# Transposing attention probabilities by DMA instead of by identity matmuls, in a hybrid conformer and attention block

**Profiler page.** One profiled execution on the slowest core, in us unless ns is written; L12 is line 12 of the kernel. 1 busy time (PEld: TensorE's weight loads), 2 busy tenths in 40 slices (PEclk: granted clock), 3 DMA queues, 4 the chain that ended last, 5 costly groups with the idle time before them and its releaser, 6 DMA issues.

```text
span 1975.3 us, 32707 instructions; the slowest of 8 cores (1962.7 to 1975.3 us)
## 1 busy us (share of the span) xinstructions
PE 1853.7 (94%) x10928; PEld 967.9 (49%) x10928; DVE 1088.5 (55%) x2413; ACT 825.2 (42%) x1702; POOL 112.3 (6%) x206
## 2 busy tenths in 40 slices
PE   8999997677689999999999999999999999999997
PEld 5555556543344544444454444444444444444443
DVE  6566665565545636563765466555646663653432
ACT  6454441245533445443445444443444453433210
POOL 1000000000000000000000000000000000000000
PEclk9999996688889999999999999999999999999999
DMA  8568644884028977323622362344235322522542
GB/s 188 117 169 215 174 116 148 275 225 143 6 37 209 210 156 237 110 86 107 213 96 89 114 213 91 102 144 165 86 102 186 129 85 99 174 106 97 192 144 102
DMA packets 78610, 279.32 MB, mean 141 GB/s; under 512 B 7574, under 2 KB 41928, under 8 KB 59111
## 3 DMA queue, kind: packets, MB, share of 16 engines
q1 hardware_dynamic: 72959, 244.34, 36.4%
q0 software_dynamic: 4768, 31.66, 9.8%
q10 hardware_dynamic: 720, 1.23, 0.2%
HBM read 254.25 MB, written 65.10 MB: 162 GB/s over the span
## 4 chain that ended last, share of the span: by engine, by line
PE 84%; DVE 5%; issue 3%; DMA 3%; ACT 3%; POOL 0%; DVEq 0%; SPq 0%; ACTq 0%; POOLq 0%
PE pair L671 14%; PE pair L644 14%; PE pair L655 14%; PE pair L401 9%; PE pair L550 6%; PE pair L536 5%; PE pair L514 3%; PE pair L516 3%; PE pair L522 2%; PE pair L479 2%; PE pair L490 2%; DVE small L1047 2%; PE pair L464 2%; PE pair L384 2%; ACT arena L822 1%
## 5 line engine op out<-in xcount | busy, mean ns | idle before, releaser
L644 PE MATMUL pair<-arena 128*128 128x512 bf16 x1408 | 332.6, 379 | 1.6 <-DVE arena L1132 1.6
L655 PE MATMUL pair<-arena 128*128 128x512 bf16 x1408 | 332.6, 379 | 0.0
L671 PE MATMUL pair<-arena 128*128 128x512 bf16 x1408 | 322.5, 379 | 0.0
L1047 DVE TENSOR_REDUCE small<-pair 128x1 f32<-128x384 f32 (+1 forms) x256 | 128.7, 544 | 190.2 <-PE pair L467 189.9
L780 ACT ACTIVATE arena<-pair,small 128x384 bf16<-128x384 f32 (+1 forms) x256 | 144.2, 568 | 210.3 <-DVE small L1051 209.9
L1091 DVE TENSOR_TENSOR arena<-pair,arena 128x512 f32<-128x512 f32 x192 | 128.4, 688 | 169.4 <-PE pair L516 92.2
L816 ACT ACTIVATE arena<-arena 128x1024 bf16<-128x1024 f32 x87 | 92.3, 1061 | 303.1 <-DVE arena L1091 285.6
L893 ACT ACTIVATE arena<-pair 128x512 f32<-128x512 f32 x176 | 105.2, 598 | 271.6 <-PE pair L644 229.0
L401 PE MATMUL pair<-arena 128*128 128x512 bf16 (+1 forms) x1024 | 214.5, 354 | 0.0
L644 PEld LDWEIGHTS pair<-arena 128*128 128x128 bf16 x1408 | 135.7, 98 | 156.1 <-issue 1.7
L671 PEld LDWEIGHTS pair<-arena 128*128 128x128 bf16 x1408 | 134.7, 98 | 150.1 <-issue 1.2
(11 more groups left out here) (116 smaller groups left out, 2159.4 us busy)
## 6 DMA issues: line engine op xcount, KB each, us to landing
arena<-s_gu SPq DMA_DIRECT2D x77, 1024.0 KB, 4.9
arena<-x SPq DMA_DIRECT2D x64, 512.0 KB, 6.8
arena<-s_wd SPq DMA_DIRECT2D x28, 1024.0 KB, 4.8
out<-arena SPq DMA_DIRECT2D x32, 512.0 KB, 4.4
arena<-w_gate_up POOLq DMA_DIRECT2D x11, 1024.0 KB, 10.9
s_gu<-arena SPq DMA_DIRECT2D x11, 1024.0 KB, 9.9
arena<-s_wd SPq DMA_DIRECT2D x14, 768.0 KB, 4.1
s_y<-arena SPq DMA_DIRECT2D x4, 2058.0 KB
```

The lines of the kernel that those rows point to most:

```text
L644: i = pe.matmul(bank[2 * (c % 2)][:], w4[:, 0, k, (c % 2) * P:(c % 2 + 1) * P], hTf[:, k, :], start=(k == 0), stop=(k == KC - 1))
L655: i = pe.matmul(bank[2 * (c % 2) + 1][:], w4[:, 1, k, (c % 2) * P:(c % 2 + 1) * P], hTf[:, k, :], start=(k == 0), stop=(k == KC - 1))
L671: i = pe.matmul(bank[t][:], actT[:, c, t * P:(t + 1) * P], w3[:, c - c0, :], start=(c == 0), stop=(c == NFC - 1))
L1047: i = dve.tensor_reduce(a[:, 0, hh:hh + 1], at["sc", n, pp, h2][:, 0:w1], AX.X, ALU.max)
```

**Timings so far.**

| what | value |
|---|---|
| time, median of 3 runs | 1978.82 us (1978.26 to 1979.84) |
| profiled execution, its own time | 1976.37 us |
| its span, slowest core | 1975.3 us |
| spans of the 8 cores | 1962.7 to 1975.3 us |
| TensorE busy with matmuls | 1853.7 us (94%) |
| VectorE, ScalarE, GpSimd busy | 1088.5, 825.2, 112.3 us |
| chain that ended last: TensorE | 84% |
| chain: DMA; VectorE; ScalarE; issue | 3%; 5%; 3%; 3% |
| TensorE busy in the window 1120 to 1270 us | 148.41 of 150.00 us, granted clock 1.00 |
| DMA share in the same window | 0.39 |

**Computes.**

```python
# x: (4096, 1024) for each core; mem: (256, 1024)
u = rms_norm(x) @ W_in + b_in
conv = silu(layer_norm(depthwise_conv31(glu(u))))
# local attention: 32 blocks of 128 queries, 8 heads of 64,
# keys of the block before, the block itself and the block after
p = softmax_with_sink(q @ k.T / 8, band |i - j| <= 128)     # 128 x 384 per head
x = x + concat(conv, p @ v) @ W_out + b_out
# memory attention: 4 heads of 256, 256 memory tokens
pm = softmax(rms_norm(x) @ w_q @ km.T / 16)                 # 128 x 256 per head
x = x + (pm @ vm) @ w_o
# channel mixer, 2816 hidden channels
x = x + (silu(h @ w_gate) * (h @ w_up)) @ w_down            # h = rms_norm(x)
out = rms_norm(x)
```

**Modification.** Local attention blocks from 6 on (`NLP`) and memory attention tiles from 4 on (`NMP`) no longer transpose on TensorE. SyncE issues one DMA that transposes the whole `Pt` (128 x 3072 bf16) into `PTd`, which lies over the three `PTt` buffers, and one that transposes `Pm` (128 x 1024 bf16) into `PmT`. The copies of ScalarE for them go too. In the slots, the transpose of the local attention is issued at 9 (it stood at 10) and its product stands at 14 in place of 12; that of the memory attention is issued at 10 (it stood at 11) and its product stands at 15 in place of 13. The load of `qkv` moves from slot 13 to 15. The next exponentials wait for the DMA that reads the probabilities. Two set-up waits are merged into one.

```diff
+    PTd = view(181.625, BF16, 24, P)
...
+    NLP = 6
+    NMP = 4
...
-    KW = dict(out=0, r1=1, sq=2, var=3, xn=4, tr=4, cp=5, sc=6, mx=7, ex=9, nm=9, pt=11, pc=11, mo=13, r2=14)
+    KW = dict(out=0, r1=1, sq=2, var=3, xn=4, tr=4, cp=5, sc=6, mx=7, ex=9, nm=9, pt=10, pc=11, mo=15, r2=16)
...
     AW = dict(sc=(2, 3, 5, 6), ex=(3, 4, 6, 7), dx=8, nm=8, pt=10, pc=10, pv=12, po=12, ld=13)
+    AD = dict(sc=(2, 3, 5, 6), ex=(3, 4, 6, 7), dx=8, nm=8, pt=9, pc=None, pv=14, po=14, ld=15)
...
-            wpe.wait_ge(s_cp, tr_of(n + 1))
+            if n < NLP:
+                wpe.wait_ge(s_cp, tr_of(n + 1))
+            else:
+                wpe.wait_ge(d_pt, 16 * (n - NLP + 1))
...
+                pt = PTt[s_][:, 4 * h2:4 * h2 + 4, :] if n < NLP else PTd[:, 3 * h2 + s_:3 * h2 + s_ + 19:6, :]
+                i = pe.matmul(o, qkv[:, s_, 768 + 64 * h2:768 + 64 * h2 + P], pt,
...
-            if k == A["pt"]:
+            if k == A["pt"] and n < NLP:
                 for i in range(len(blocks(n))):
                     p_trans(n, i)
...
-            wpe.wait_ge(m_cp, n + 1)
+            if n < NMP:
+                wpe.wait_ge(m_cp, n + 1)
+            else:
+                wpe.wait_ge(d_mp, 16 * (n - NMP + 1))
...
-            wact.wait_ge(s_tr, tr_of(n))
+            wact.wait_ge(s_tr, tr_of(min(n, NLP)))
+            if n > NLP:
+                wact.wait_ge(d_pt, 16 * (n - NLP))
...
+        def p_turn(n):
+            wsp.wait_ge(s_nrm, n + 1)
+            wsp.wait_ge(s_pv, n)
+            sp.dma_start_transpose(out=PTd, in_=Pt.rearrange("p a b -> p (a b)")).then_inc(d_pt, 16)
+
+        def m_turn(n):
+            wsp.wait_ge(m_nrm, n + 1)
+            wsp.wait_ge(m_mm, 2 * n)
+            sp.dma_start_transpose(out=PmT, in_=Pm.rearrange("p a b -> p (a b)")).then_inc(d_mp, 16)
...
+                for n, k in win_chain(w, hb):
+                    if k == KW["pt"]:
+                        m_turn(n)
                 for n, k in win_att(w, hb):
-                    if k == AW["ld"] and n + 2 < NB:
+                    if k == AD["pt"]:
+                        p_turn(n)
+                    if k == AD["ld"] and n + 2 < NB:
                         qkv_load(n + 2)
```

More of the change, by code:

```diff
@@ L227, in build_program @@
     d_out = [sem("d_out%d" % k) for k in range(NXR)]
-    c_set, c_zer, c_wh, c_vec, c_pad = sem("c_set"), sem("c_zer"), sem("c_wh"), sem("c_vec"), sem("c_pad")
+    c_zer, c_wh, c_vec, c_pad = sem("c_zer"), sem("c_wh"), sem("c_vec"), sem("c_pad")
     tz, tz_dve, tz_act = sem("tz"), sem("tz_dve"), sem("tz_act")
@@ L244, in build_program @@
         sem(n) for n in ("s_sc", "s_max", "s_neg", "s_exp", "s_d1", "s_dx", "s_da", "s_rec", "s_nrm", "s_tr", "s_cp", "s_pv", "s_o"))
+    d_pt, d_mp = sem("d_pt"), sem("d_mp")
     o_mm, o_add = sem("o_mm"), sem("o_add")
@@ L489, in pv @@
             for x, (s_, h2) in enumerate(pairs):
-                i = pe.matmul(o, qkv[:, s_, 768 + 64 * h2:768 + 64 * h2 + P], PTt[s_][:, 4 * h2:4 * h2 + 4, :],
+                pt = PTt[s_][:, 4 * h2:4 * h2 + 4, :] if n < NLP else PTd[:, 3 * h2 + s_:3 * h2 + s_ + 19:6, :]
+                i = pe.matmul(o, qkv[:, s_, 768 + 64 * h2:768 + 64 * h2 + P], pt,
                               start=(x == 0), stop=(x == len(pairs) - 1))
@@ L559, in chain @@
                 m_scores(n, k - K["sc"])
-            if k == K["pt"]:
+            if k == K["pt"] and n < NMP:
                 m_ptr(n)
@@ L730, in pe_program @@
                 for n, k in win_att(w, hb):
-                    att(n, k, AW)
+                    att(n, k, AD)
                 if w + 2 < NG and hb in (34, 38):
@@ L803, in att @@
                 d_exp(n)
-            if k == A["pc"]:
+            if k == A["pc"] and n < NLP:
                 for i in range(len(blocks(n))):
@@ L826, in m_exps @@
             wact.wait_ge(m_neg, n + 1)
-            wact.wait_ge(m_pt, n)
+            wact.wait_ge(m_pt, min(n, NMP))
+            if n > NMP:
+                wact.wait_ge(d_mp, 16 * (n - NMP))
             for h in range(4):
@@ L848, in chain @@
                 m_exps(n)
-            if k == K["pc"]:
+            if k == K["pc"] and n < NMP:
                 wact.wait_ge(m_pt, n + 1)
@@ L1194, in z_scaled @@
             dve.scalar_tensor_tensor(xa, xa, st_z[n % 2][:, 2:3], gfin[:], ALU.mult, ALU.mult).then_inc(z_x, 1)
-        dve.memset(bpad, 0.0).then_inc(c_set, 1)
-        dve.memset(bout_pad[:], 0.0).then_inc(c_set, 1)
+        dve.memset(bpad, 0.0)
+        dve.memset(bout_pad[:], 0.0)
         dve.memset(zero, 0.0).then_inc(c_zer, 1)
@@ L1354, in pool_program @@
         pool.dma_start(out=mask[:], in_=mask_d).then_inc(d_mask, 16)
-        wpool.wait_ge(c_set, 2)
+        wpool.wait_ge(c_zer, 1)
         pool.dma_start(out=bpad[0:1, :], in_=b_in_d.unsqueeze(0)).then_inc(d_bin, 16)
```

**Forecast.** TensorE's matmuls were taken to bound the channel mixers; 39 us for local transposes, 13 us for memory transposes and 3 us of ScalarE wait gave 1924 us, and 8 us of new waits made it 1932 us, range 1915 to 1985 us.

**Outcome.** Faster: a run takes 1.1% less time than it did.

The kernel with the change takes 1958.67 us (median; 1955.56 to 1959.99 in the executions that were compared), against 1978.82 us before: ratio 0.9893 with a 95% interval of 0.9877 to 0.9908, faster by 20 us. The forecast was 1932 us. The profiled execution took 1959.99 us, and its slowest core has a span of 1959.0 us (the eight cores: 1940.2 to 1959.0 us; before 1962.7 to 1975.3 us).

The account below looks back on a forecast made before the run.

Parts of the forecast that it names:

- That TensorE sets the time in the mixers, so that what leaves its order shortens them: Channel mixers: TensorE's matmuls run almost without gaps at full clock, so removing its work shortens the kernel unless new waits appear.
- The ceiling of 55 us: Most the change could save, to 1924 us: 39 us local transposes, 13 us memory transposes, 3 us waiting for ScalarE.
- a wait of TensorE for ScalarE: At line 522 TensorE waits 8.6 us for ScalarE; part of it, say 3 us, may go.
- That a transposing DMA goes about at the rate of a plain load of its size and lands before the product: Each tile's transposes: plain 768 KB lands after 4.1 us; the product stands about 8.6 us behind issue, less normalising.
- The step that failed: Transposes land in time also behind half a weight load; if somewhat slower, 0.3 us for each of 26 blocks, 8 us.
- The way to the other side: Transposes at a third of plain rate land after 12 us; 26 waits cost 104 us, giving 2028 us; chance of slower 0.18.

**Why the prediction was wrong.**

The forecast was 1932 us, 47 us less than before; 1958.67 us were measured, 20 us less. The main cause: the change gave most of what was forecast in channel mixers 1 to 6 and lost more than half of it again in mixer 0, the first of the eight, where GpSimd's casting weight loads (they read f32 and write bf16) held up the transposing DMAs. On the slowest cores those six mixers together became 35.7 us shorter and mixer 0 became 21.2 us longer. The first memory transpose took 18.3 to 32.7 us on the eight cores there. With one casting load held until it had landed, it took 3.2 us on all eight, and mixer 0 came to 189.4 to 194.7 us on the six cores at a granted clock of 0.964 to 0.968 (the other two: 0.948 and 0.951), against 195.9 to 209.5 us.

- *That TensorE sets the time in the mixers, so that what leaves its order shortens them: right.* An undisturbed middle mixer went from 185.8 to 178.7 us, 7.1 us less. The forecast's own rates (32.6 us for 520 transposes of the local attention, 0.45 us for the 8 of a memory tile) give 7.8 us for the four local blocks and four memory tiles of a mixer.
- *The ceiling of 55 us: somewhat high.* 39 and 13 us of it were for the transposes that leave, about a tenth too much by the middle mixer. Further 3 us were put on a wait of TensorE for ScalarE that did not go (8.7 us before, 11.2 us after, from 800 to 1860 us): it belongs to the transposes of the normalised activations, which share the source line. A shared line is not a shared cause.
- *That a transposing DMA goes about at the rate of a plain load of its size and lands before the product: right in mixers 1 to 6, but for the start of mixer 1.* Undisturbed, 768 KB of local probabilities land after 5.6 us, a plain load of 768 KB after 4.3 us; on the slowest core the products wait 0.1 and 0.2 us from 800 to 1860 us. At the start of mixer 1 TensorE waited 4.9 and 3.8 us on two of the eight cores, for local transposes issued 1.4 us behind a plain weight load of 1 MB, which landed after 11.7 and 11.0 us.
- *The step that failed: that it lands in time also behind half a weight load, everywhere, with 0.3 us of waiting for each block, 8 us in all.* The loads that were priced were plain bf16 loads, read from the middle of the run. Mixer 0 has others, and the trace before showed them: 11 loads of 1 MB issued by GpSimd from the f32 gate and up weights, seven of them in mixer 0, that took 10.9 us each (median), and a DMA share of 0.75 from 640 to 800 us against 0.30 to 0.41 in the windows from 970 us on (two of the windows are shown; the DMA share is the last number but one):

```profile
arena<-w_gate_up POOLq DMA_DIRECT2D x11, 1024.0 KB, 10.9
...
640.00:800.00 160.00, 157.68 (x915) 78.91 (x914) 92.20 (x206) 74.48 (x161) 12.20 (x22) 1.00 0.75 196
...
970.00:1120.00 150.00, 147.62 (x864) 74.11 (x863) 82.02 (x186) 66.79 (x144) 6.04 (x11) 1.00 0.30 104
```

  On the slowest core TensorE waited 22.2 us in mixer 0 for transposing DMAs, 15.8 us of it at the very first, where 8 us had been allowed for the whole run.
- *The way to the other side, a transposing DMA at a third of the plain rate:* it was real in kind, but for one mixer. With two casting loads put into mixer 3, the two transposes beside them took 10.8 to 23.1 us (3.0 to 7.9 us without), the mixer grew from 179.3 to 192.7 us (medians of the cores), and the kernel took 1976.6 us.

Rivals were tried. With the transposes of mixer 0 left on TensorE, mixer 0 took its 188.2 to 189.6 us again and the first transposing DMAs, now in mixer 1, landed after 3.1 to 9.0 us on seven cores; so it is not the first use. With the first casting load held, SyncE's small loads and stores still followed right behind the transpose; so it is not SyncE's order of issue. With the two loads issued by GpSimd in mixer 3 from the bf16 copy, without a cast, mixer 3 stayed at 178.9 to 180.0 us; so it is not any second queue of loads. Whether the conversion or the doubled read of f32 holds the transposes stays open. The kernel with the first casting load held ended at 1931.2 to 1941.3 us on those six cores, near the forecast; its fastest execution took 1944.59 us, and that of the kernel with four casting loads held 1937.97 us. In none of these runs did mixer 0 get below the 188.2 us of before, so the gain that was forecast there was never seen.

What remains of the difference is the slowest core. With the transposes left on TensorE in mixer 0 the profiled spans average 1937.9 us and the slowest is 1951.0 us; before, 1972.1 and 1975.3 us. On that slowest core the first transpose in mixer 1 landed after 12.3 us, its issue alone having taken SyncE 10.0 us, and TensorE waited 5.2 us for it; mixer 5 of that core took 5.0 us longer than the median too, with a transpose that landed after 10.3 us. No casting load was in flight at either; at the first, a plain 1 MB load had been issued 1.4 us before, as with the two late transposes named above. All three such cases were late, but the cause was not tested.

The Trainium skill, "DMA: Bandwidth & Descriptors", section "Rules for kernel authors", says: "A transpose next to ordinary DMAs needs nothing". That is about what software must wait for and says nothing of time; here a transpose next to casting loads took up to 32.7 us.

**What to carry to other kernels.**

Before work moves from an engine to the DMA queues, look at each stage's DMA issues, not at the mean: the price has to be taken from the stage with the worst neighbours, here the one mixer in which weights were still being cast. Where a transposing DMA must share a stretch with loads that cast from f32, start the cast after the transpose has landed, or leave the transposes of that stretch on TensorE; the first brought mixer 0 to 189.4 to 194.7 us and the second to 188.2 to 189.6 us, from 195.9 to 209.5 us. An instruction that waits in an in-order queue also holds what stands behind it: while GpSimd waited 9.7 us for a transpose, ScalarE waited as long for a normalisation that stood behind.

**What the runs showed of the hardware.**

- The transposing DMA works in small packets. The page counts 110272 more packets under 512 bytes than before; 26 local and 28 memory transposes of 3072 and 1024 packets of 256 bytes make 108544. Undisturbed, 768 KB landed after 5.6 us and 256 KB after 3.1 us; a plain load of 768 KB took 4.3 us. The Trainium skill, "Advanced Engine Details and Errata", section "X-Bar Transpose (TRN2)", calls such DMAs as fast as regular ones. The trace agrees only roughly: 5.6 against 4.3 us.
- Its issue occupies SyncE's queue for 3.62 us (768 KB) and 1.26 us (256 KB), and for 7.6 to 10.0 us in the three cases 1.4 us behind a plain 1 MB load:

```profile
1001.81 3.62 SPq L1496 DMA_TRANSPOSE arena<-arena  x1
1005.59 1.26 SPq L1501 DMA_TRANSPOSE arena<-arena  x1
1006.94 0.53 SPq L1472 DMA_DIRECT2D arena<-s_gu  x1
```

- A casting load and a transpose slow each other: the second casting load of mixer 0, in flight with the first memory transpose, took 15.7 to 30.9 us on the eight cores, and 9.7 to 12.7 us in the same place before. With the two casting loads put into mixer 3 the DMA engines counted as busy while they moved mostly 13 to 30 GB/s for some 10 us.
- A wait of TensorE costs more than its length. During the 15.80 us of idling the granted clock fell to 0.50 (1.2 of 2.4 GHz), it was still there from 611 to 615 us, and eight matmuls took 3.57 instead of 1.89 us.
